# Channel sums moved between convolution taps, gated pairs kept in PSUM, and two products moved ahead in an attention mixer

**Profile.** The page is one execution under the profiler, slowest core; times in us unless marked ns, Lnnn a source line. Parts: engine busy times, 40 slices in busy tenths (PEclk is TensorE's granted clock), DMA queues, the critical chain, the costliest instruction groups (busy, mean ns, idle before and its releaser), DMA issues.

```text
span 2662.3 us, 29312 instructions
## 1 busy us (share of the span) xinstructions
PE 2573.7 (97%) x11859; PEld 2101.0 (79%) x11859; DVE 1325.6 (50%) x2009; ACT 929.5 (35%) x1537; POOL 1044.9 (39%) x480
## 2 busy tenths in 40 slices
PE   8989999899999998999999999999999999999999
PEld 6778878788888887878888788887766677788887
DVE  6655666565556686475544632224355544422222
ACT  3424334222224385322223232223455543222221
POOL 4333333554444410554444544443222133544443
PEclk9989999899999997999999999999999999999999
DMA  4112221354453200355532233322111112233332
GB/s 149 48 48 64 72 66 61 104 175 165 161 163 103 95 33 8 111 174 160 165 111 95 89 99 99 95 95 72 64 48 48 48 56 88 87 95 96 101 96 87
DMA packets 70982, 252.56 MB, mean 95 GB/s; under 512 B 8000, under 2 KB 8512, under 8 KB 70848
## 3 DMA queue, kind: packets, MB, share of 16 engines
q1 hardware_dynamic: 58752, 210.27, 24.6%
q10 hardware_dynamic: 12096, 40.42, 4.7%
HBM read 248.56 MB, written 2.10 MB: 94 GB/s over the span
## 4 chain that ended last, share of the span: by engine, by line
PE 86%; DVE 11%; ACT 3%; issue 1%; ACTq 0%; DVEq 0%
PE ps L486 25%; PE ps L487 24%; PE ps L488 24%; PE ps L502 2%; DVE tmpm L1371 2%; DVE arena L1371 1%; PE ps L564 1%; PE ps L630 1%; DVE XL L1380 1%; PE ps L713 1%; PE ps L715 1%; PE ps L714 1%; DVE arena L1648 1%; PE ps L533 1%; PE ps L632 1%; PE ps L526 1%
## 5 line engine op out<-in xcount | busy, mean ns | idle before, releaser
L2065 POOL TENSOR_TENSOR WL<-raw,WH 128x1024 fp32r<-128x1024 f32 x391 | 949.5, 2432 | 1329.1 <-ACT WH L886 1322.3
L486 PE MATMUL ps<-XH,WH 128*128 128x512 f32 x3160 | 1255.1, 397 | 42.1 <-DVE XL L1371 15.6
L488 PE MATMUL ps<-XH,WL 128*128 128x512 f32 x3160 | 1240.8, 393 | 0.0
L487 PE MATMUL ps<-XL,WH 128*128 128x512 f32 x3160 | 1240.7, 393 | 0.0
L486 PEld LDWEIGHTS ps<-XH,WH 128*128 128x128 f32 x3160 | 601.2, 190 | 178.4 <-issue 15.4
L488 PEld LDWEIGHTS ps<-XH,WL 128*128 128x128 f32 x3160 | 599.5, 190 | 127.1
L487 PEld LDWEIGHTS ps<-XL,WH 128*128 128x128 f32 x3160 | 600.8, 190 | 124.1 <-issue 1.8
L886 ACT ACTIVATE WH<-raw 128x1024 fp32r<-128x1024 f32 x306 | 321.6, 1056 | 668.8 <-PE ps L488 480.4
L1371 DVE SCALAR_TENSOR_TENSOR arena<-arena,ps 128x512 f32<-128x512 f32 x88 | 60.4, 686 | 333.8 <-ACT arena L1087 310.5
L2063 POOL CAST WH<-raw 128x1024 fp32r<-128x1024 f32 x85 | 95.7, 1126 | 266.7 <-PE ps L488 243.4
L1371 DVE SCALAR_TENSOR_TENSOR tmpm<-arena,tmpm 128x512 f32<-128x512 f32 x44 | 83.4, 1895 | 152.1 <-ACT arena L1082 152.1
(11 more groups left out here) (251 smaller groups left out, 2039.6 us busy)
## 6 DMA issues: line engine op xcount, KB each, us to landing
raw<-in_w SPq DMA_DIRECT2D x394, 512.0 KB, 3.7
arena<-in_w_mod ACTq DMA_DIRECT2D x72, 512.0 KB, 4.0
o_out<-h SPq DMA_DIRECT2D x8, 256.0 KB, 2.0
h<-in_x SPq DMA_DIRECT2D x4, 256.0 KB, 8.0
h<-in_x ACTq DMA_DIRECT2D x4, 256.0 KB, 6.8
raw<-in_w SPq DMA_DIRECT2D x2, 256.0 KB, 4.4
arena<-in_c ACTq DMA_DIRECT2D x1, 512.0 KB, 5.9
vec<-in_vec ACTq DMA_DIRECT2D x1, 295.5 KB, 10.7
```

Of the source, the lines that this page charges most:

```text
L486: e.matmul(b, wh, XH[:, x, :], start=i == 0, stop=False)
L487: e.matmul(b, wh, XL[:, x, :], start=False, stop=False)
L488: p = e.matmul(b, wl, XH[:, x, :], start=False, stop=i == len(slots) - 1)
L2065: e.tensor_tensor(lo, x, hi.bitcast(F32), SUB).then_inc(*did(("split", c)))
```

**Old kernel.**

| | us |
|---|---|
| median of 3 runs | 2665.86 (2658.72 to 2667.08) |
| profiled execution | 2664.17 |
| its span in the profile | 2662.3 |
| TensorE products busy | 2573.7 (97%) |
| TensorE weight loads busy | 2101.0 (79%) |
| VectorE busy | 1325.6 (50%) |
| GpSimd busy | 1044.9 (39%) |
| ScalarE busy | 929.5 (35%) |
| mean granted TensorE clock | 0.974 of full speed |

**Reference program.**

```python
# first block: layer 0 is a state-space mixer, layer 1 a convolution module
h = h + mamba2_mixer(rmsnorm(h))
h = h + swiglu_ffn(rmsnorm(h))            # f0
h = h + conformer_conv_module(rmsnorm(h))
h = h + swiglu_ffn(rmsnorm(h))            # f1
x = rmsnorm(h)
# second block: every norm is modulated by a vector c
x = x + 0.5 * g1 * swiglu(norm(x))        # f2
x = x + g2 * attention_mixer(norm(x))     # windowed and differential attention
x = x + 0.5 * g3 * swiglu(norm(x))        # f3

def conformer_conv_module(u, ...):
    h = u @ w_pw1 + b_pw1                       # 1024 -> 2048
    a, g = jnp.split(h, 2, axis=-1)
    h = a * jax.nn.sigmoid(g)
    h = causal_depthwise_conv(h, dw_w, dw_b)    # 31 taps in each channel
    h = jax.nn.silu(layernorm(h, ln_g, ln_b))   # mean and variance over the channels
    return h @ w_pw2 + b_pw2

def swiglu_ffn(u, w_gate, w_up, w_down):
    return (jax.nn.silu(u @ w_gate) * (u @ w_up)) @ w_down
```

**Change tried.** Fewer taps run on TensorE: 92 in place of 100. The first channel sums stand between taps of tiles 5 and 6, and the later sums between taps of tile 7, with ScalarE's squares and diagonals in the matching order. The second mean is read from PSUM, without a widened copy in SBUF. In the gating, ScalarE makes the linear part of tiles 1 to 7, and rounds a tile before it makes the linear part of the next. In the SwiGLUs the products stay in the PSUM banks of gate and up, and rounding reads them there. In the mixer the products for `qa` 2 and 3 stand ahead of the first sums or between them.

```diff
@@ -22,7 +22,7 @@
 AHEAD = 3
 NX = 16
 K = 31
-TAPS = [0, 0, 0, 14, 18, 24, 24, 20]
+TAPS = [0, 0, 0, 14, 18, 22, 22, 16]
 EPS, EPS2 = 1e-5, 1e-6
 TILES = (41 * 8 + 16 * 8) + 4 * (44 * 8 + 22 * 8) + (16 * 8 + 8 * 8) + (34 * 8 + 2 * 8 * 4 + 8 * 8)
 CHUNKS = -(-TILES // CT)
@@ -164,10 +164,10 @@
             slots[s + 2].append(("k3", n, i))
         if n == "v":
             slots[s].append(("v1", n, i))
-    yield from (("k0", "ka", 0), ("v0", "va", 0), ("k1", "ka", 0), ("v1", "va", 0), ("q0", "qa", 0), ("k2", "ka", 0),
-                ("q1", "qa", 0), ("q0", "qa", 1), ("k3", "ka", 0), ("q2", "qa", 0), ("q1", "qa", 1), ("l", "qa", 2),
-                ("q0", "qa", 2), ("q2", "qa", 1), ("q1", "qa", 2), ("l", "qa", 3), ("q0", "qa", 3), ("q2", "qa", 2),
-                ("q1", "qa", 3))
+    yield from (("k0", "ka", 0), ("v0", "va", 0), ("q0", "qa", 0), ("l", "qa", 2), ("k1", "ka", 0), ("q1", "qa", 0),
+                ("q0", "qa", 1), ("v1", "va", 0), ("l", "qa", 3), ("q0", "qa", 2), ("k2", "ka", 0), ("q1", "qa", 1),
+                ("q2", "qa", 0), ("k3", "ka", 0), ("q0", "qa", 3), ("q1", "qa", 2), ("q2", "qa", 1),
+                ("q1", "qa", 3), ("q2", "qa", 2))
     for s in slots:
         yield from s
     for n, i in lins[31:]:
@@ -725,31 +725,42 @@
                 for i in range(2, NT):
                     linear([("pw", 0, 8 + i)], [pw1(8 + i)], X8, x_at, CB)
                     linear([("pw", 0, i)], [pw1(i)], X8, x_at, XB if i < IN_PSUM else CB)
-                for i in range(3, 7):
-                    taps(i)
+                def squares_of(i):
+                    w.wait_ge(*at("csq", i))
+                    token_sums(var, tmp[i % 4], one, i == 0, i == NT - 1).then_inc(
+                        *did(("vs", i), *((("sum", "var", 0),) if i == NT - 1 else ())))
+
+                def mean_of(i):
+                    w.wait_ge(*at("cen", i))
+                    p = token_sums(mean, cv[i], one, i == 4, i == NT - 1)
+                    if i == NT - 1:
+                        p.then_inc(*did(("sum", "mean", 1)))
+
+                taps(3)
+                taps(4)
                 b = bank(("mean", 0), XB)
-                for i in range(4):
+                for i, (t, k0, k1) in enumerate(((5, 0, 8), (5, 8, 16), (5, 16, K), (6, 0, 6))):
+                    taps(t, k0, k1)
                     w.wait_ge(*at("cv", i))
                     p = token_sums(b, cv[i], one, i == 0, i == 3)
                 p.then_inc(*did(("sum", "mean", 0)))
-                taps(7, 0, 8)
+                taps(6, 6, 14)
                 w.wait_ge(*at("mean", 0))
                 spread(("mw", 0), small("mean", 0), XB)
-                taps(7, 8)
+                taps(6, 14)
                 mean, var = bank(("mean", 1), XB), bank(("var", 0), XB)
-                for i in range(NT):
-                    if i >= 4:
-                        w.wait_ge(*at("cen", i))
-                        p = token_sums(mean, cv[i], one, i == 4, i == NT - 1)
-                        if i == NT - 1:
-                            p.then_inc(*did(("sum", "mean", 1)))
-                    w.wait_ge(*at("csq", i))
-                    token_sums(var, tmp[i % 4], one, i == 0, i == NT - 1).then_inc(
-                        *did(("vs", i), *((("sum", "var", 0),) if i == NT - 1 else ())))
+                for i in range(4):
+                    taps(7, 2 * i, 2 * i + 2)
+                    squares_of(i)
+                for i in range(4, NT):
+                    taps(7, 4 * i - 8, 4 * i - 6)
+                    mean_of(i)
+                    taps(7, 4 * i - 6, 4 * i - 4)
+                    squares_of(i)
                 w.wait_ge(*at("mean", 1))
-                spread(("mw", 1), small("mean", 1), CB)
+                spread(("mw", 1), small("mean", 1), XB)
                 w.wait_ge(*at("var"))
-                for n in range(3):
+                for n in range(2):
                     bank(("t", n), XB)
                 spread(("vw", 0), small("var"), CB)
@@ -1075,20 +1086,14 @@
                 def pair(g, i, j):
                     t = ff_t[j % 4]
-                    if n < 2:
-                        w.wait_ge(*at("fy", n, j))
-                        if j >= 4:
-                            w.wait_ge(*at("x", "a", n, j - 4))
-                        A(t, tmp[j % 2], ACT.Tanh, scale=0.5).then_inc(*did(("ft", n, j)))
-                    else:
-                        w.wait_ge(*at("sum", "gate", n, j))
-                        if j >= 4:
-                            w.wait_ge(*at("x", "a", n, j - 4))
-                        A(t, ps("gate", n, j), ACT.Tanh, scale=0.5).then_inc(*did(("ft", n, j)))
+                    w.wait_ge(*(at("fy", n, j) if n < 2 else at("sum", "gate", n, j)))
+                    if j >= 4:
+                        w.wait_ge(*at("fa", n, j - 4))
+                    A(t, ps("gate", n, j), ACT.Tanh, scale=0.5).then_inc(*did(("ft", n, j)))
                     w.wait_ge(*at("fa", n, j))
                     if g >= 2 and i == 0:
                         w.wait_ge(*at("sum", "down", n, g - 2, NT - 1))
-                    A(XH[:, 8 + 4 * (g % 2) + i, :], t, ACT.Copy).then_inc(*did(("xhi", "a", n, j)))
+                    A(XH[:, 8 + 4 * (g % 2) + i, :], ps("up", n, j), ACT.Copy).then_inc(*did(("xhi", "a", n, j)))
                     extra()
                 def extra():
@@ -1186,6 +1191,21 @@
                         yield
                 diagonal = diagonals()
+
+                def diagonals_to(n):
+
+                    while built[0] < min(n, len(tap_list)):
+                        next(diagonal)
+                        built[0] += 1
+
+                built = [0]
+
+                def square(i):
+                    w.wait_ge(*at("cen", i))
+                    if i >= 4:
+                        w.wait_ge(*at("vs", i - 4))
+                    A(tmp[i % 4], cv[i], ACT.Square).then_inc(*did(("csq", i)))
+
                 for i in range(NT):
                     round_weights("pw", 0, i)
                     g = cgl[i % 3]
@@ -1200,33 +1220,42 @@
                         w.wait_ge(*at("wlo"))
                         A(fh[:, a0:a0 + K - 1 + T], xp[i][:, 0:K - 1 + T], ACT.Copy).then_inc(*did(("xp_hi", i)))
                     if i == 5:
-                        for _ in diags:
-                            next(diagonal)
-                for _ in diagonal:
-                    pass
-                sqrt_table()
+                        diagonals_to(len(diags))
+                first = sum(TAPS[:7])
                 for i in range(NT):
-                    w.wait_ge(*at("cen", i))
-                    if i >= 4:
-                        w.wait_ge(*at("vs", i - 4))
-                    A(tmp[i % 4], cv[i], ACT.Square).then_inc(*did(("csq", i)))
+                    diagonals_to(first + (2 * i if i < 4 else 4 * i - 8) + len(diags) - 1)
+                    if i == 0:
+                        sqrt_table()
+                    square(i)
                 w.wait_ge(*at("varv"))
                 v = small("var")[:, 0:4]
                 A(v, v, ACT.Sqrt, bias=eps_col(EPS), scale=1.0 / (P * NT)).then_inc(*did(("sd", "var")))
                 A(junk, eps_col(EPS), ACT.Tanh)
-                w.wait_ge(*at("cen", NT - 1))
-                widen(rs[1], ("mw", 1), ("mu", 1))
                 round_weights("p2", 0, ahead=0)
-                for i in range(NT + 1):
-                    if i < NT:
-                        w.wait_ge(*at("cn", i))
-                        if i >= 3:
-                            w.wait_ge(*at("cy", i - 3))
-                        A(ps("t", i % 3), cv[i], ACT.Tanh, bias=cols(hlb, i), scale=cols(hg, i)).then_inc(*did(("cyt", i)))
-                    if i:
-                        w.wait_ge(*at("cy", i - 1))
-                        w.wait_ge(*at("sum", "tap", 7))
-                        A(XH[:, 7 + i, :], cv[i - 1], ACT.Copy).then_inc(*did(("xhi", "cv", i - 1)))
+                def gate(i):
+                    w.wait_ge(*at("cn", i))
+                    if i >= 2:
+                        w.wait_ge(*at("cy", i - 2))
+                    A(ps("t", i % 2), cv[i], ACT.Tanh, bias=cols(hlb, i), scale=cols(hg, i)).then_inc(*did(("cyt", i)))
+
+                def linear_part(i):
+                    A(tmp[i % 4], cv[i], ACT.Identity, bias=cols(hlb, i), scale=cols(hg, i)).then_inc(*did(("zi", i)))
+
+                def high(i):
+                    w.wait_ge(*at("cy", i))
+                    w.wait_ge(*at("sum", "tap", 7))
+                    A(XH[:, 8 + i, :], cv[i], ACT.Copy).then_inc(*did(("xhi", "cv", i)))
+
+                gate(0)
+                high(0)
+                gate(1)
+                linear_part(1)
+                for i in range(1, NT):
+                    if i + 1 < NT:
+                        gate(i + 1)
+                    high(i)
+                    if i + 1 < NT:
+                        linear_part(i + 1)
                 sqrt_table()
                 for m in range(NT):
```

(98 more changed lines are left out.)

**After the run.** New time over old: 0.991, so faster.

The kernel after takes 2639.7 us (median of 4 runs, 2637.76 to 2641.48) against 2664.4 us for the kernel before (2658.72 to 2667.08): a ratio of 0.991, 95% interval 0.9892 to 0.9928, or 24.7 us less.

The account below looks back on a forecast made before the run. TensorE, busy 97% of the span, sets the time, so gains come only where it idles or runs slowly. Convolution 14 us, mixer 3 and gated pairs nothing sum to 17 us, so 2649 us; range 2641 to 2659 us.

Parts of the forecast that it names:

- The convolution, forecast 14 us: Third block's convolution: earlier first sums, fewer TensorE taps and a shorter path to the closing linear gain together about 14 us.
- VectorE's wait of 18.7 us for the first sums: Third block's convolution: first sums behind 60 taps instead of 80 come some 13 us sooner; most of the wait goes.
- The last tile was to be centred about 10 us sooner: End of the convolution: with earlier sums and eight more tap operations, VectorE reaches its last centred tile about 10 us sooner.
- The path from the second mean to the closing linear: Convolution's end: no widened mean, four VectorE operations a tile instead of five, earlier first gate; closing linear another 4 us forward.
- Eight taps moved to VectorE: Convolution: eight taps leave TensorE (5.3 us) and become eight VectorE operations at about 0.6 us, 5 us.
- The mixer, forecast 3 of a possible 8 us: Attention mixer's start: two products ahead of the first sums gain 3 us of the roughly 8 us this could give.
- the discount for the rotations: Attention mixer: only 3 us of roughly 8 counted, since the rotations now come in a cluster behind the products.
- The gated pairs, forecast "nothing either way": SwiGLUs: gated pairs in PSUM shorten VectorE and ScalarE work beside a full TensorE, longer held banks have slack; no gain or loss.
- The way to a slower kernel, 2675 us: Convolution and mixer: TensorE waits for squares and diagonals, tile 7's taps finish late, clustered rotations stall; 2675 us, slower 0.05.

**Why the direction was right and the size too small.**

The kernel gained 24.7 us where 17 were forecast. The main cause of the measured gain is the convolution's order of work, and within it the place of the first channel sums: the stage fell from 241.9 to 227.7 us, and with these sums put back behind the taps of tiles 3 to 6, and the rest of the change in place, it took 239.1 us and the kernel 2649.84 us instead of 2639.7. The forecast had named this cause. What it missed came from two places that it priced too low: the start of the attention mixer, and the gated pairs of the SwiGLUs.

- **The convolution, forecast 14 us: 14.2 in the two traces, 14.6 in the trace of a kernel with that part alone.** The forecast was that VectorE's wait of 18.7 us for the first sums would mostly go, as they would come some 13 us sooner; VectorE took them 15.5 us sooner and its wait fell to 0.8 us. The last tile was to be centred about 10 us sooner: it ended at 1039.1 us of the span before and 1028.5 after. The path from the second mean to the closing linear was to be 4 us shorter: from 1043.0 to 1057.2 us before, from 1030.5 to 1040.6 after, 14.2 against 10.2 us. Between the two stretches 1.9 us more went, which the forecast had not priced, so that the closing linear started 16.6 us earlier. Nor was it foreseen that 2.4 us of this would be lost again in that linear, where TensorE now waits 2.0 us for GpSimd's low part of the weights. That the sum still gave 14 is in part luck, two misses of opposite sign. Timed, this part alone gave 10.3 us (interval 6.4 to 13.6); why that is less than its stage gained stays open.
- **Eight taps moved to VectorE, forecast as 5.3 us less for TensorE and 5 us more for VectorE:** the two do not cancel. Once the sums come early VectorE has time and TensorE has none. With 100 taps on TensorE again the stage took 234.1 us, and VectorE waited 13.9 us for the last taps. Eight taps are 8 x 0.70 = 5.6 us of products; the stage lost 6.4. The terms do not add up, since putting back either the sums or the taps alone takes most or nearly half of the gain away. The 0.6 us for a tap on VectorE was read from 17 operations of the gating, none of them a tap; where the kernel before makes five taps in a row they take 3.36 us, 0.67 each.
- **The mixer, forecast 3 of a possible 8 us: the term was mis-sized.** The stage fell by 7.8 us, and with the new order alone by 8.2, while that kernel's time fell by 5.8 us (ratio 0.9977, 0.9968 to 0.9986). The failed step is the discount for the rotations "in a cluster behind the products": in the trace of the new order alone TensorE waits ahead of no rotation, and for 0.9 us in all in that stretch, where the kernel before waited 3.0. Two linears of 24 products, some 5.3 us each at 45 products in 10 us, stand where the chain of sums, roots and reciprocals had left TensorE short of work, and it keeps its clock: in the first 50 us it makes 229 products at 0.95 of full clock where it made 199 at 0.84.
- **The gated pairs, forecast "nothing either way": this step failed.** With the pairs alone the kernel took 2658.59 us against 2663.17, 4.6 us less (ratio 0.9983, 0.9974 to 0.9992), and 2658.04 with only the scaled gate kept in PSUM. The forecast priced the pairs as work "beside a full TensorE", from its busy share of 97% over the whole span. In the first groups of the SwiGLUs of the first two layers (f0, f1) VectorE's work is not hidden like that: beside the pairs it reduces two modulation tiles each, and one operation of the pair took 1.90 us on average against 0.69 for its like, because both its operands lay in SBUF while GpSimd was subtracting. Late by that, VectorE freed banks late, and in the profiled execution TensorE waited 3.3 us for one in f1, with a granted clock of 0.83 in those 10 us.
- **The way to a slower kernel, 2675 us:** it did not come. The forecast gave no terms for that figure, and no run shows it. TensorE was to wait for ScalarE's squares and diagonals at every pair of taps; in the kernel after its products wait 0.7 us in total for the squares, and for no diagonal.

So the failed steps are the 3 us for the mixer, which by the stages gave some 5 us more, and the nothing for the pairs, which gave the timed 4.6 us (interval 2.1 to 6.9). The two first traces alone would have misplaced the second: of the 4.6 us that f1 fell between them, 3.8 us also appear in the two kernels whose SwiGLUs are those of before (374.5 us each, with the convolution's part alone or the mixer's order alone). There the operation's wait depends on where GpSimd's subtraction happens to stand. The second and third such operations of f1 took 2.61 us each in the kernel before, and 1.50 us each in those two kernels; in f0 with the convolution's part alone the same two took 2.61 us, and f0 lost 4.6 us. Taken together, f0 and f1 took 741.1 to 745.7 us in these three traces and 737.8 to 739.5 us in the five of kernels with the gate in PSUM. The three parts timed alone add up to 20.7 us against 24.7 together; the intervals (6.4 to 13.6, 3.7 to 8.5, 2.1 to 6.9, and 19.2 to 28.8 for the whole) allow them to be simply additive, and whether any of the 4 us is a real interaction stays open.

**What to carry to other kernels.**

Read a small reduction by its place in the queue of the busy engine: moved here ahead of work that does not need it, it cost TensorE nearly nothing (0.7 us of waits) and gave VectorE 18 us back, and then the balance of taps between the engines had to be set anew. Look for operations that take three times as long as their like in the same shape: here they had two SBUF operands and stood beside GpSimd, and keeping one operand in PSUM gave 4.6 us, though VectorE's busy share looked harmless. Where such a wait depends on chance, trust the times of several runs over the difference of two traces.

**What the runs showed of the hardware.**

VectorE's 128x512 operation with two SBUF operands took 0.69 to 2.94 us in the same kernel. The 32 of 44 that started during a subtraction of GpSimd all ended 0.55 us after it; the other 12 took 0.69 us. With one operand in PSUM all 44 took 0.69 or 0.70 us. A busy share of 50% hid this. Whether executions also agree better without it is not shown: the kernel before ranged over 9.9 us (28 runs, 2656.6 to 2666.48) and the one with only the scaled gate kept in PSUM over 3.1 us (11 runs), but the one with the whole change save the early sums, which keeps the gate in PSUM too, ranged over 7.2 us in six.
